# Differential attention: the take of scores and the combination of the two maps moved one row tile further ahead of the values

## What was changed

VectorE's round i takes tile i+2 and then combines tile i+1, where it took tile i+1 and combined tile i. TensorE's round i issues the scores of tile i+3, where it issued those of tile i+2. ScalarE's order is unchanged, and so is the number of all buffers (`HELD` is 2, as before). Some waits are restated for the new order.

```diff
     RING = 4
+    AHEAD, HELD = 3, 2
...
+        def wait_turned(eng, H, i):
+
+            if i >= 2:
+                eng.wait_ge(s["a_turned"], after(GROUPS * H + first_group[i - 1]))
+            elif not (isinstance(H, int) and H == 0):
+                eng.wait_ge(s["a_turned"], after(GROUPS * H - sum(groups[T - 1 + i:])))
...
                     if g == 0:
-                        pe.wait_ge(s["a_done"], after(T * H + i + 1))
+                        pe.wait_ge(s["a_done"], after(HELD + T * H + i + 1))
...
-                        if not (last and i + 2 >= T):
-                            ahead_to = ahead(H, u, i, 2)
+                        if not (last and i + AHEAD >= T):
+                            ahead_to = ahead(H, u, i, AHEAD)
                             for step, _ in enumerate(scores(*ahead_to), 1):
...
-                for i in range(2):
+                for i in range(AHEAD):
                     for _ in scores(0, 0, i):
                         pass
...
-                    if not (isinstance(H, int) and H == 0 and i == 0):
-
-                        dve.wait_ge(s["a_done"], after(T * H + i - 1))
+
+                    dve.wait_ge(s["a_done"], after(T * H + i + 1))
...
-                    if i >= 2:
+                    if not (isinstance(H, int) and H == 0 and i < 2):
 
                         dve.wait_ge(s["o_copied"], after(T * H + i - 1))
...
-                    dve.wait_ge(s["a_turned"], after(GROUPS * H + first_group[max(i - 1, 0)]))
-                    nc.vector.scalar_tensor_tensor(a[i % 2][:, 0:n], s_sb[i % 2][:, 1, 0:n], weight[:, :],
-                                                   s_sb[i % 2][:, 0, 0:n], ALU.mult, ALU.add).then_inc(s["a_done"], 1)
+                    wait_turned(dve, H, i)
+                    nc.vector.scalar_tensor_tensor(a[i % 2][:, 0:n], s_sb[i % HELD][:, 1, 0:n], weight[:, :],
+                                                   s_sb[i % HELD][:, 0, 0:n], ALU.mult, ALU.add).then_inc(s["a_done"], 1)
 
                 def head(H, u, last):
                     for i in range(T):
+                        if not (last and i + 2 >= T):
+                            take(*ahead(H, u, i, 2))
                         if not (last and i + 1 >= T):
-                            take(*ahead(H, u, i, 1))
-                        combine(H, u, i)
+                            combine(*ahead(H, u, i, 1))
...
                 dve.sem_inc(s["piece_free"], RING)
+                dve.sem_inc(s["a_done"], HELD)
...
                 take(0, 0, 0)
+                take(0, 0, 1)
+                combine(0, 0, 0)
                 over_heads(dve, head)
```

More of the change, by code:

```diff
@@ L1536, in attention @@
         q_lo = [sb(f"q_lo{u}", [P, SEQ], F32R) for u in range(2)]
-        s_sb = [sb(f"s{i}", [P, 2, SEQ]) for i in range(2)]
+        s_sb = [sb(f"s{i}", [P, 2, SEQ]) for i in range(HELD)]
         a = [sb(f"a{i}", [P, SEQ]) for i in range(2)]
@@ L1740, in exps @@
                     act.wait_ge(s["neg_done"], after(T * H + i + 1))
-                    nc.scalar.activation(s_sb[i % 2][:, m, 0:n], s_sb[i % 2][:, m, 0:n], ACT.Exp,
+                    nc.scalar.activation(s_sb[i % HELD][:, m, 0:n], s_sb[i % HELD][:, m, 0:n], ACT.Exp,
                                          bias=neg[i % 2][:, m:m + 1],
@@ L1818, in take @@
                             if cut > lo_:
-                                ins = nc.vector.tensor_scalar(s_sb[i % 2][:, m, lo_:cut],
+                                ins = nc.vector.tensor_scalar(s_sb[i % HELD][:, m, lo_:cut],
                                                               ps_s[n % RING][:, 0:cut - lo_], far[u][:, :], None,
@@ L1826, in take @@
                                 ins = nc.vector.tensor_tensor_reduce(
-                                    out=s_sb[i % 2][:, m, start:hi_], in0=ps_s[n % RING][:, start - lo_:hi_ - lo_],
+                                    out=s_sb[i % HELD][:, m, start:hi_], in0=ps_s[n % RING][:, start - lo_:hi_ - lo_],
                                     in1=bias[u][:, NEAR - (n_keys - start):NEAR], scale=1.0, scalar=-3.0e38,
```

## What the kernel has to compute

```python
s = jnp.einsum('bqhmd,bkhmd->bhmqk', qs, ks).astype(F32) * (DIFF_DH ** -0.5)   # m: two maps, DIFF_DH = 64
rel = q_pos[:, None] - k_pos[None, :]
bias = jnp.moveaxis(rel_bias.astype(F32)[t5_bucket(rel)], -1, 0)
s = s + bias[None, :, None]
s = jnp.where(rel >= 0, s, jnp.finfo(F32).min)
p = jax.nn.softmax(s, axis=-1)
a = p[:, :, 0] - lam * p[:, :, 1]
return jnp.einsum('bhqk,bkhd->bqhd', a, v.astype(F32))                          # d: 128
```

## Where the time went without the edit

| | |
|---|---|
| time, median of three | 3785.05 us |
| the profiled execution: time, span | 3788.77 us, 3787.0 us |
| mean granted TensorE clock of the profiled execution | 0.959 |
| busy over the whole span: PE, DVE, ACT | 3424.4, 1771.8, 1099.7 us (90%, 47%, 29%) |
| attention, 2400 to 2500 us: PE, DVE, ACT busy of 100 us | 86.79, 83.92, 64.22 us |
| attention, 2700 to 2800 us: PE, DVE, ACT busy of 100 us | 82.93, 84.72, 66.96 us |

### Profiler output for the unedited kernel

One profiled execution on the slowest core, in us unless ns is written; L12 is line 12 of the kernel. 1 busy time (PEld: TensorE's weight loads), 2 busy tenths in 40 slices (PEclk: granted clock), 3 DMA queues, 4 the chain that ended last, 5 costly groups with the idle time before them and its releaser, 6 DMA issues. The chain is left out here.

```text
span 3787.0 us, 54465 instructions
## 1 busy us (share of the span) xinstructions
PE 3424.4 (90%) x19319; PEld 2764.8 (73%) x19319; DVE 1771.8 (47%) x4120; ACT 1099.7 (29%) x1875; POOL 118.9 (3%) x158
## 2 busy tenths in 40 slices
PE   9999997995999989999999888888888778589999
PEld 7888995773888868888888666666666645378887
DVE  2123113555555542111113388887888734455554
ACT  2111102332121212111111166666666522311111
POOL 0000002110000000000000000000000000000000
PEclk9999998997999999999999989999999988799999
DMA  4621213336222224122221311111110088622221
GB/s 169 87 79 64 81 48 103 116 103 227 87 78 84 77 78 137 70 73 73 77 78 60 93 43 46 41 46 41 45 40 12 15 316 311 232 85 76 89 76 48
DMA packets 199098, 350.72 MB, mean 93 GB/s; under 512 B 19005, under 2 KB 109918, under 8 KB 198894
## 3 DMA queue, kind: packets, MB, share of 16 engines
q1 hardware_dynamic: 198894, 348.04, 27.9%
HBM read 243.50 MB, written 104.47 MB: 92 GB/s over the span
## 5 line engine op out<-in xcount | busy, mean ns | idle before, releaser
L362 PE MATMUL in_ps_y<-in_w_hi,in_x_hi 128*128 128x512 f32 (+2 forms) x1920 | 725.3, 378 | 0.0
L366 PE MATMUL in_ps_y<-in_w_hi,in_x_lo 128*128 128x512 f32 (+2 forms) x1920 | 722.2, 376 | 0.0
L364 PE MATMUL in_ps_y<-in_w_lo,in_x_hi 128*128 128x512 f32 (+2 forms) x1920 | 722.1, 376 | 0.0
L366 PEld LDWEIGHTS in_ps_y<-in_w_hi,in_x_lo 128*128 128x128 f32 x1920 | 361.5, 188 | 60.4
L362 PEld LDWEIGHTS in_ps_y<-in_w_hi,in_x_hi 128*128 128x128 f32 x1920 | 361.8, 188 | 59.8 <-ACT in_out L437 0.6
L364 PEld LDWEIGHTS in_ps_y<-in_w_lo,in_x_hi 128*128 128x128 f32 x1920 | 361.7, 188 | 58.9
L506 DVE COPY in_out<-in_ps_y 128x512 f32<-128x512 f32 (+2 forms) x88 | 56.7, 645 | 686.2 <-PE in_ps_y L366 647.0
L1819 DVE TENSOR_SCALAR_CACHE_REDUCE att_s<-att_ps_s,att_far 128x256 f32<-128x256 f32 (+3 forms) x608 | 328.4, 582 | 43.5 <-PE att_ps_s L1665 35.4
L1692 PE MATMUL att_ps_o<-att_v,att_a_t 128*128 128x128 f32 x2176 | 305.6, 289 | 32.5 <-ACT att_a_t L1753 31.6
L1692 PEld LDWEIGHTS att_ps_o<-att_v,att_a_t 128*128 128x128 f32 x2176 | 268.7, 196 | 85.5 <-ACT att_a_t L1753 58.5
L1741 ACT ACTIVATE att_s<-att_s,att_neg 128x128 f32<-128x128 f32 (+15 forms) x256 | 306.8, 1199 | 7.7 <-DVE att_neg L1836 7.6
(11 more groups left out here) (256 smaller groups left out, 4792.4 us busy)
## 6 DMA issues: line engine op xcount, KB each, us to landing
smp_k_pg<-in_cache_k SPq DMA_DIRECT2D x64, 512.0 KB, 5.7
smp_v_pg<-in_cache_v SPq DMA_DIRECT2D x64, 512.0 KB
res_factors<-factors SPq DMA_DIRECT2D x34, 512.0 KB
res_o<-mixer_out SPq DMA_DIRECT2D x34, 512.0 KB, 4.5
factors<-in_out SPq DMA_DIRECT2D x64, 256.0 KB, 2.0
in_stage<-in_diff_w_in SPq DMA_DIRECT2D x16, 1024.0 KB, 8.5
gla_x<-gla_qka SPq DMA_DIRECT2D x17, 520.0 KB, 3.5
gla_v<-gla_v SPq DMA_DIRECT2D x17, 512.0 KB, 4.3
```

What stands on the lines that cost most here:

```text
L362: nc.tensor.matmul(bank[:, cols], x_hi[:, k, rows], w_hi[:, k, cols], start=(k == 0), stop=False)
L364: nc.tensor.matmul(bank[:, cols], x_hi[:, k, rows], w_lo[:, k, cols], start=False, stop=False)
L366: mm = nc.tensor.matmul(bank[:, cols], x_lo[:, k, rows], w_hi[:, k, cols], start=False, stop=(k == KD - 1))
```

## Timing with the edit

The edit cost 15.2% of the run time.

The kernel took 4362.22 us (median of four, 4359.69 to 4365.24) where the kernel before took 3785.88 us beside it: 1.1521 times as long, 95% interval 1.1501 to 1.1541. The profiled execution had a span of 4360.6 us (3787.0 before) and a mean granted clock of 0.889 (0.959 before).

A forecast was written before the change was run, and what follows sets the result against it. With TensorE and VectorE both busy about 84% in attention, how their lists mesh sets the end. A late tile's 5.4 us more, scaled by width, made 368 us for 8 heads, less some given back, 350: 4135 us, 4040 to 4220.

The forecast's parts named there:

- The direction and the circle: In attention, take, turns, copies, exponential and combination follow each other: 46 us a head, 368 for 8; chance of slower 0.94.
- more idling may lower the granted clock: In attention, added TensorE waiting might lower the clock it is granted; the prediction gave this no size.
- the sum: For a late tile, TensorE 7.3 us plus 1.8, 2.0, 0.5, 2.1 and 1.5: 15.2 us where 9.76 was before.
- waits given back: Where TensorE waited before, some of the added 368 us is regained, leaving 350 us more.
- The prediction's account of what changed: VectorE formerly took a whole tile during turns, copies and exponential; now tile i+1's combination follows take i+2; no separate size.
- The second exponential behind the copies: In ScalarE's unchanged list, tile i+1's second exponential follows tile i's first two copies, themselves behind its turns; no separate size.
- The wait that the change takes away: TensorE's 65.4 us wait for `a` before its turns goes, since `a` of tile i is ready a round early.
- The other side that the prediction named: With exponentials early enough, the chain hides behind the value products, only 65.4 us falls away: 3720 us; faster had chance 0.04.

## Afterwards

### Why the prediction was right in kind and wrong in size

**The main cause.** TensorE's scores now run three row tiles ahead of the turns in its ordered list, where they ran two, while ScalarE's exponentials stay one tile ahead. VectorE combines tile i+1 only when its exponentials are done. ScalarE reaches these only behind the output copy of tile i-1, which needs all products of that tile, and the second of them also behind the first copies of the turns of tile i. TensorE comes to these products and turns only behind score steps of tiles i+2 and i+3, which need ring banks; and VectorE empties these banks in its take of tile i+2, which stands behind the combination of tile i. What ran side by side became one circle from combination to combination. With the scores put back to two tiles ahead, and nothing else, the kernel took 3795.7 us in place of 4362.2. With the scores left at three and the exponentials moved a tile ahead as well, which opens the circle at its other end, it took 3838.1 us.

**The direction and the circle: right.** The prediction worked out, for a late tile, 15.2 us from turn to turn where the kernel before needed 9.76, and 46 us a head, 368 for 8 heads, of added waiting. The trace shows 376 us more of TensorE's idle time in front of its score steps, turns and products. That the totals lie so near is in part luck: counted from output copy to output copy, a head's idle time grew by 20.9 us in tiles 9 to 12 (forecast 21.2), by 20.6 in tiles 5 to 8 (15.2) and by 5.4 in tiles 1 to 4 (9.6).

**The step that failed: "more idling may lower the granted clock", a term that the sum left at nothing.** It was 202 us of TensorE's busy time (3424.4 to 3626.0). TensorE now waits 4 to 7 us in eight of a head's sixteen tiles, and behind such a wait it ran slower for some microseconds. In one late tile, 1792 keys wide, the 3.5 us behind a wait of 6.31 us had a granted clock of 0.53 and the next 5.3 us one of 1.00; score products of 0.40 us took 0.63. The granted clock of the whole attention fell from 0.95 to 0.75, a mean between the two levels of 1.2 and 2.4 GHz. In such a tile nearly all of TensorE's work stands in the circle, so slow products lengthen it: 17.1 us for the late tile, not 15.2. TensorE's part of it, from the third score step to the next turns, took 8.8 us where the sum had 7.3, and 0.7 us are a part of VectorE's work that the sum had left out. With thirty products that nobody reads put in front of the third score step, where TensorE waited, its part of a tile of the same width took 7.3 us at a clock of 1.00, and the circle 15.6 us. With eighteen in each such place the kernel fell from 4362.2 to 4258.9 us. This gives back half of the 202 us; that the rest is the clock as well is read from the busy times and no run took it away. Adding 202 us to the predicted 4135 gives 4337, and dropping the 18 us that were taken off for waits given back gives 4355.

The Trainium skill, "TensorE: Matmul & The Clock Gate", section "HAM oscillation — how this bites in real kernels", tells of a kernel that waits for data in every step of its loop and so starts every step at the lower clock; this trace agrees, with a wait on another engine in place of the DMA (0.63 us against 0.40 behind a wait of 6.31 us).

**The prediction's account of what changed: half wrong.** It said that before, VectorE took a whole tile while turns, copies and exponential ran, and that now the combination behind take i+2 is that of tile i+1. It was that of tile i+1 before, too: the sequence take 0, take 1, combine 0, take 2, combine 1 is the same in both kernels, and only TensorE's order moved. The run with the scores put back shows it.

**The second exponential behind the copies: one of two links.** On ScalarE's side the prediction closed the circle there alone. With both exponentials put ahead of the copies the kernel still took 4219.1 us, 143 less than the change. Where the scores ahead have two steps (tiles 1 to 4) that took back most of the loss; where they have four, little. There the first exponential, too, stands behind the output copy, and that behind all products of the tile before (2850.20 behind 2849.27 in the trace of the changed kernel), so the circle stays closed.

**The wait that the change takes away: gone as forecast, and worth nothing here.** The turns' 65.4 us of waiting for the combined maps fell to 0.5 us. The reason is not, as forecast, that the maps are combined a round earlier, for VectorE's sequence is the old one; the turns come later, behind a later score tile. The waiting moved to the score steps, 19.1 to 441.2 us. The other side that the prediction named, 3720 us if the chain hides behind the products with the values, did not come: the products stand behind the score step in the same list, and with their operands ready at 2853.04 they began only at 2861.04 us, behind the step that had waited 7.19 us. That TensorE's products run in the order of its list is also in the Trainium skill, "TensorE: Matmul & The Clock Gate", section "Step-by-step: what each phase is for"; the trace agrees with these 7.19 us.

### What to carry to other kernels

Running one engine's list further ahead is a change of order, not of depth: write down, for each engine, what stands in front of what after the move, and follow one item around all of them; if it comes back to the same engine without passing a buffer that was filled a round earlier, the overlap is gone. When one stage moves ahead, look for every stage that feeds back to it: here the exponentials had to go with the scores to open the circle (3838.1 us in place of 4362.2), and even then nothing was gained over the 3788.1 us of the kernel before. And when a forecast adds some microseconds of TensorE waiting to every tile, price the clock behind each wait from rows at both levels, in a serial circle at its full length.

### What the runs showed of the hardware that was not expected

Work without any use made a kernel faster: 1152 products (2304 instructions, 271.8 us busy) in 64 places where TensorE waited took 103.4 us off its time; thirty in each place, 6.86 us long, took off only 66.6 us. A product of 128x128 in float32 is listed as two instructions, a turn (a transpose) of the same size as one. Eight turns took 1.09 us; thirty products, 60 instructions, lasted 6.86 us where 3.9 had been reckoned. Behind a wait of 6.31 us TensorE ran for 3.5 us at a granted clock of 0.53 and then at 1.00; behind the next, of 7.19 us, it was 0.54 for as long. TensorE's busy time grew by 202 us in all, of a loss of 574.
